# GpSimd computes the low half of every eighth expert weight unit

### What is the reference?

```python
def swiglu(h, w1, w3, w2):
    return (jax.nn.silu(h @ w1) * (h @ w3)) @ w2
...
    xb = h_ext[slot_tok].reshape(n_blocks, MOE_BLOCK, D)

    def expert_block(args):
        xblk, e = args
        return swiglu(xblk, w1[e], w3[e], w2[e])
...
D_MODEL = 1024
D_FF_EXPERT = 3584
N_EXPERTS = 8
```

### Which lines change?

In each block, units 5, 13, 21, ... 77 (10 of 84) have their low part made by GpSimd with the same subtraction. They are counted by a semaphore of their own; TensorE and the queue that loads the weights wait for the one or the other. The loader waits for TensorE's use of the unit where its second unit is one of GpSimd's.

```diff
+POOL_UNITS = list(range(5, BLOCK_UNITS, 8))
+DVE_UNITS = [m for m in range(BLOCK_UNITS) if m not in POOL_UNITS]
...
+        def expert_unit_split(eng, n, m):
+
+            if m in POOL_UNITS:
+                expert_unit_used(eng, n, m)
+            else:
+                eng.wait_ge(lo_ready, len(UNITS) + n * len(DVE_UNITS) + sum(1 for u in DVE_UNITS if u <= m))
...
-                sp.wait_ge(lo_ready, len(UNITS) + blk * BLOCK_UNITS + 2 * (m - HRING) + 2)
+                last = 2 * (m - HRING) + 1
+                if last < 0:
+                    expert_unit_split(sp, blk - 1, last + BLOCK_UNITS)
+                else:
+                    expert_unit_split(sp, blk, last)
                 half_load(m, expert)
...
-                    pe.wait_ge(lo_ready, len(UNITS) + n * BLOCK_UNITS + m + 1)
+                    if m in POOL_UNITS:
+                        pe.wait_ge(lo_ready_pool, n * len(POOL_UNITS) + POOL_UNITS.index(m) + 1)
+                    else:
+                        pe.wait_ge(lo_ready, len(UNITS) + n * len(DVE_UNITS) + DVE_UNITS.index(m) + 1)
...
             def low_unit(n, m):
+                if m in POOL_UNITS:
+                    return
                 dve.wait_ge(hi_ready, len(UNITS) + n * BLOCK_UNITS + m + 1)
...
+            def expert_lows(n, part):
+                for m in part:
+                    pool.wait_ge(hi_ready, len(UNITS) + n * BLOCK_UNITS + m + 1)
+                    i = (len(UNITS) + m) % NW
+                    src = half_slot(m // 2)[:, (m % 2) * UNIT:(m % 2 + 1) * UNIT]
+                    pool.tensor_tensor(WL[:, i, :], src, WH[:, i, :].bitcast(F32), ALU.subtract
+                                       ).then_inc(lo_ready_pool, 1)
+
+            with pool.Fori(0, NE) as e:
+                expert_lows(e, POOL_UNITS)
```

More of the change, by code:

```diff
@@ L367, in build @@
         lo_ready = sem("weights_lo_ready")
+        lo_ready_pool = sem("weights_lo_ready_pool")
         unit_done = sem("unit_done")
@@ L629, in _ @@
                 elif m >= HRING:
-                    sp.wait_ge(lo_ready, len(UNITS) + 2 * (m - HRING) + 2)
+                    expert_unit_split(sp, 0, 2 * (m - HRING) + 1)
                 half_load(m, 0)
@@ L1928, in _ @@
             pool.wait_ge(fnw_in, 16)
+            def expert_lows(n, part):
[7 more added lines that the diff above has]
+                expert_lows(e, POOL_UNITS)
+            pool.wait_ge(regs_ready, 1)
+            over = pool.value_load(regs[0:1, 0:1], min_val=0, max_val=OVER)
+            for j in range(OVER):
+                with pool.If(over > j):
+                    expert_lows(NE + j, POOL_UNITS)
 _INS = ['x', 'meta', 'rel_bias', 'norm_mix', 'w_in', 'hg_lb_logits', 'hg_norm_w', 'da_lambda', 'da_subln_w',
```

### What did one profiled run look like?

One profiled execution on the slowest core, in us unless ns is written; L12 is line 12 of the kernel. 1 busy time (PEld: TensorE's weight loads), 2 busy tenths in 40 slices (PEclk: granted clock), 3 DMA queues, 4 the chain that ended last, 5 costly groups with the idle time before them and its releaser, 6 DMA issues.

```text
span 1649.7 us, 24731 instructions
## 1 busy us (share of the span) xinstructions
PE 1566.5 (95%) x8697; PEld 1351.9 (82%) x8697; DVE 1273.2 (77%) x1531; ACT 1083.7 (66%) x1394; POOL 71.6 (4%) x51
## 2 busy tenths in 40 slices
PE   6699899999999888999999999999999999999995
PEld 5688789999888877888888888888888888888884
DVE  4379655554457747998998998998998998998995
ACT  3356544443447546887787787887887887787884
POOL 0004200000002500000000000000000000000000
PEclk9799999999999988999999999999999999999998
DMA  6522134455342178998998998998998998998960
GB/s 198 191 103 103 52 134 173 133 199 171 136 154 103 52 262 304 377 366 318 373 369 313 364 382 313 365 380 313 370 370 317 362 390 306 369 376 312 376 229 29
DMA packets 189228, 433.43 MB, mean 263 GB/s; under 512 B 6827, under 2 KB 9080, under 8 KB 189156
## 3 DMA queue, kind: packets, MB, share of 16 engines
q1 hardware_dynamic: 187456, 429.48, 71.6%
q0 software_dynamic: 1232, 2.60, 0.8%
q10 hardware_dynamic: 468, 0.40, 0.1%
HBM read 430.58 MB, written 1.87 MB: 262 GB/s over the span
## 4 chain that ended last, share of the span: by engine, by line
PE 88%; DVE 4%; DMA 3%; ACT 2%; issue 1%; DVEq 0%; ACTq 0%; POOL 0%; SPq 0%
PE bank L691 79%; DMA ring<-in_w_in_dram 3%; PE bank L964 2%; PE bank L995 1%; PE bank L1045 1%; PE bank L802 1%; PE bank L774 1%; DVE w_lo L436 1%; PE bank L680 0%; DVE tiles L1540 0%; PE bank L940 0%; PE bank L749 0%; PE bank L866 0%; ACT tiles L1187 0%; PE bank L761 0%
## 5 line engine op out<-in xcount | busy, mean ns | idle before, releaser
L1700 DVE TENSOR_TENSOR w_lo<-ring,w_hi 128x1024 fp32r<-128x1024 f32 x675 | 810.3, 1222 | 86.9 <-ACT w_hi L1339 58.8
L1339 ACT CAST w_hi<-ring 128x1024 fp32r<-128x1024 f32 x675 | 709.0, 1055 | 172.6 <-PE bank L691 171.9
L691 PE MATMUL bank<-w_hi,xg_hi 128*128 128x512 f32 x896 | 357.1, 399 | 1.6 <-DVE xg_lo L1733 1.6
L691 PE MATMUL bank<-w_lo,xg_hi 128*128 128x512 f32 x896 | 349.6, 390 | 0.0
L691 PE MATMUL bank<-w_hi,xg_lo 128*128 128x512 f32 x896 | 348.7, 389 | 0.0
L436 DVE TENSOR_TENSOR w_lo<-ring,w_hi 128x1024 fp32r<-128x1024 f32 x138 | 175.4, 1272 | 154.9 <-ACT w_hi L429 154.8
L691 PE MATMUL bank<-x_hi,w_hi 128*128 128x272 f32 x864 | 258.9, 300 | 30.7 <-DVE w_lo L436 15.9
L691 PE MATMUL bank<-x_hi,w_lo 128*128 128x272 f32 x864 | 253.6, 294 | 0.0
L691 PE MATMUL bank<-x_lo,w_hi 128*128 128x272 f32 x864 | 253.2, 293 | 0.0
L691 PEld LDWEIGHTS bank<-w_hi,xg_hi 128*128 128x128 f32 x896 | 168.3, 188 | 36.2 <-issue 3.4
L691 PEld LDWEIGHTS bank<-w_lo,xg_hi 128*128 128x128 f32 x896 | 168.2, 188 | 35.9
(11 more groups left out here) (235 smaller groups left out, 1413.7 us busy)
## 6 DMA issues: line engine op xcount, KB each, us to landing
ring<-in_moe_w_dram SPq DMA_DIRECT2D x338, 1024.0 KB, 7.1
ring<-in_w_in_dram SPq DMA_DIRECT2D x14, 2048.0 KB, 8.0
ring<-in_dense_w_dram SPq DMA_DIRECT2D x14, 2048.0 KB, 7.8
ring<-in_w_out_dram SPq DMA_DIRECT2D x4, 2048.0 KB, 7.8
ring<-in_dense_w_dram SPq DMA_DIRECT2D x2, 1536.0 KB, 7.8
ring<-in_dense_w_dram SPq DMA_DIRECT2D x2, 1024.0 KB, 5.3
tiles<-in_x_dram SPq DMA_DIRECT2D x1, 1024.0 KB, 5.6
out_dram<-u_tok SPq DMA_DIRECT2D x2, 512.0 KB, 3.8
```

The costliest lines, as they stand in the source:

```text
L691: i = pe.matmul(out, *((w, x) if w_first else (x, w)), start=start and k == 0 and p == 0, stop=stop and k == len(pairs) - 1 and p == 2)
L1339: act.copy(WH[:, (len(UNITS) + m) % NW, :], src).then_inc(hi_ready, 1)
L1700: dve.tensor_tensor(WL[:, i, :], src, WH[:, i, :].bitcast(F32), ALU.subtract).then_inc(lo_ready, 1)
```

### What were the times without the change?

| | before |
|---|---|
| median time | 1650.89 us |
| span of the profiled execution | 1649.7 us |
| TensorE (PE) busy | 1566.5 us, 95% |
| VectorE (DVE) busy | 1273.2 us, 77% |
| ScalarE (ACT) busy | 1083.7 us, 66% |
| GpSimd (POOL) busy | 71.6 us, 4% |
| chain that ended last | PE 88%, DVE 4%, DMA 3% |

### What was predicted before the run?

TensorE bounds the expert stage before; VectorE was to become the bound, 91.3 less 10.0 plus 19.7 making 101.0 us of 100, some 10 us over the stage, plus a little from TensorE's short waits: 1664 us, range 1650 to 1692.

### Did it help?

The edit hardly moved the run time (+0.3%).

The changed kernel takes 1655.24 us (median of six runs, 1654.12 to 1656.45) against 1650.24 us before (six runs, 1648.37 to 1651.26): 1.003 times as long, 95% interval 1.0018 to 1.0041. It is slower by 5.0 us. The profiled execution has a span of 1652.3 us, against 1649.7 us.

A forecast was written before the change was run, and what follows sets the result against it.

The forecast's parts named there:

- Taking work off VectorE gains nothing: Expert stage: TensorE is busy for all of 1000 to 1100 us, so relieving VectorE, busy 91.29 us, shortens nothing.
- The engines exclude each other: GpSimd's 128x1024 subtractions in the expert stage: VectorE stands still while GpSimd works on such operands, 2.40 us each.
- VectorE stands still for GpSimd's 2.40 us, eight times in 100 us: Expert stage: 8.2 units give up 10.0 us and add 19.7 us standstill, taking VectorE from 91.3 to 101.0 of 100.
- A little more from short waits of TensorE behind a GpSimd unit: Right after a GpSimd unit, only three split units stand ahead of TensorE; short waits add a little, no size given.
- the 10 us of that term: Expert stage of 1000 us: VectorE becomes the bound by about 1%, adding some 10 us.
- The rival, a ring of four that absorbs every stall: Expert stage: VectorE catches up before TensorE asks, time stays about 1651 us; chance of within 0.2% was 0.27.

### Why was the prediction right in direction and too large in size?

The kernel is 5.0 us slower because the expert stage grew by 8.6 us (998.6 to 1007.2 us) while the end of the kernel became about 3 us shorter. The cause of the 8.6 us is this: at the start of each expert block (84 weight units of 128x1024, of which ten were moved, every eighth from unit 5 on) VectorE is behind, as it has the last block's result to add. When it begins unit 4's split just before GpSimd wants unit 5, GpSimd's instruction has to wait for it and takes 3.44 us in place of 2.4, and TensorE stands still for 0.6 us; the lag goes on to units 13 and 21 and costs 0.4 us more. Seven blocks lose these 1.02 us, 7.1 of the 8.6 us. With unit 5 alone given back to VectorE the stage took 1000.1 us and the kernel 1648.89 us, 0.9992 of the time before (0.9982 to 1.0002), with nine tenths of the moved work still on GpSimd. With ten units on GpSimd and only VectorE's scatter additions cut from 512 to 64 columns the stage took 1000.4 us and the kernel 1648.45 us, and GpSimd's instruction at unit 5 took 2.41 us.

- **Taking work off VectorE gains nothing: right in the expert stage.** TensorE was busy for the whole of 1000 to 1100 us before; VectorE's busy time fell by 19.5 us (1273.2 to 1253.7) and the stage was 8.6 us longer. Behind the stage the kernel did become shorter, by 3.0 us in the profiles, and the prediction had nothing for that.
- **The engines exclude each other: right.** With a GpSimd subtraction merely added and no work taken from VectorE, VectorE's own 128x1024 subtractions went from 1222 to 1408 ns in the mean, and the kernel took 1694.74 us. In the changed kernel a VectorE split issued 1.14 us before GpSimd's end took 2.22 us, and ended 1.08 us behind it. The Trainium skill, "SBUF — State Buffer", section "Who interferes with whom", says that a VectorE instruction with two SBUF inputs contends with a GpSimd instruction that reads SBUF, and that the order of issue decides who blocks. The traces of the changed kernel agree in both orders: the 2.22 us where GpSimd was first, the 3.44 us where VectorE was. With the subtraction merely added they don't always: a GpSimd instruction then took up to 5.86 us, as VectorE subtractions issued after it ran ahead of it.
- **VectorE stands still for GpSimd's 2.40 us, eight times in 100 us, so that its work comes to 101.0 of 100 us: this step failed.** The duration was right (the shortest took 2.40 us, the mean 2.63), but the whole of it was added to VectorE's work. Measured are 1.12 us for each moved unit: 595 subtractions, in the mean 0.151 us longer, over 80 units. The rest falls into time in which VectorE has no work, since the moved unit leaves its place of about 1.36 us in VectorE's sequence empty; the profile shows 1.13 us of idle time ahead of the next subtraction. Taking 1.22 us away and adding 1.12 us leaves VectorE's load about where it was: 89.04 us of 100, against 91.29 before. With VectorE's work kept and no empty place, a GpSimd instruction of at least 1.96 us held VectorE up for 1.57 us in the mean. So in the changed kernel VectorE never became the bound, and the 10 us of that term did not come.
- **A little more from short waits of TensorE behind a GpSimd unit: this was nearly the whole loss.** The prediction gave no number for it and placed it at every unit. It comes at two of ten. The split units stand in rings of four, so that unit m can be made only when TensorE has used unit m - 4. GpSimd's instruction begins 1.17 us after TensorE's last matmul of unit m - 4 ends, when ScalarE's cast of 1.06 us is done. In the kernel before, TensorE began unit m 3.92 to 4.39 us after that end. 1.17 + 2.4 = 3.6 us fits, with 0.29 to 0.81 us to spare at units 29 and later. At unit 5 there are 4.17 us, and 1.17 + 3.44 = 4.6 us does not fit; at unit 13 there are 4.39 us, and 1.17 + 3.02 = 4.2 us does; at unit 21 there are 3.92 us, and 1.17 + 2.99 = 4.2 us does not.
- **The time.** 1664 us was forecast, 14 us above the time before, and 1655.24 us measured, inside the range of 1650 to 1692 us but with little more than a third of the forecast growth. That the direction came out right is partly luck: the term that had the number gave nothing, and the one without a number gave nearly all of the loss. The rival, a ring of four that absorbs every stall, at about 1651 us, held for eight units of ten.

The sum of the two profiled executions: before the stage 3.0 us less (one profile each, with a granted clock of 0.91 from 50 to 100 us before and 0.94 after; that this is the reason is argued, not shown), in the stage 8.6 us more, behind the last matmul 3.0 us less. That makes the 2.6 us between the spans. Without the early part it is 5.6 us, which fits the 5.0 us of the medians.

### What carries over to other kernels?

Before work is moved from VectorE to GpSimd, ask whether VectorE's work bounds anything; where TensorE never waits, that stage has nothing to gain. If it is moved, cost GpSimd's instruction as latency through the ring, its wait for VectorE's instruction included, and choose units at which VectorE is not behind: here nine of ten cost about 1.5 us of stage together, and with the tenth it was 8.6 us. A standstill of a second engine is to be set against its idle time at that very point, not added to its average load.

### What did the runs show of the hardware?

The exclusion works whole instructions at a time and either way, as above. Where VectorE has its next subtraction ready, GpSimd doesn't always come in between. With a GpSimd subtraction added and all of VectorE's work kept, one GpSimd instruction was issued at 1038.10 us, and two VectorE subtractions issued after it, at 1038.82 and 1039.96 us, took their usual 1.22 us. GpSimd ended at 1042.93 us, after 4.83 us in place of 1.96 (GpSimd and VectorE timelines; the five of the second line begin at 1036.56 us):

```profile
1038.10 4.83 POOL L1935 TENSOR_TENSOR junk<-norm_w 128x1024 f32<-128x1024 f32 x1 [9.42 <-ACT w_hi L1340]
1036.56 7.46 DVE L1702 TENSOR_TENSOR w_lo<-ring,w_hi 128x1024 fp32r<-128x1024 f32 x5
```

A VectorE copy out of PSUM was not held up: in the first layer of the kernel before, one of 128x512 into SBUF took its usual 0.72 us beside a running GpSimd product (VectorE and GpSimd timelines):

```profile
164.77 0.72 DVE L1596 COPY hgrn_states<-bank 128x512 f32<-128x512 f32 x1
164.59 1.33 POOL L1900 TENSOR_TENSOR level_operands<-tiles 128x544 f32<-128x544 f32 x1 [0.18 <-ACT tiles L1187]
```

The end of the kernel became shorter, which nobody had expected. Behind the last block VectorE stood 5.3 us ahead of its next instruction before, and 2.0 us in the changed kernel, put down to issue both times (waits of each kernel's last 25 us):

```profile
DVE stat L1851 <- issue: 5.3, 1, 5.3
```

```profile
DVE stat L1870 <- issue: 2.0, 1, 2.0
```

From the start of the last matmul to the end it was 18.7 us with no unit moved, 18.8 us with two, 17.5 us with nine and 15.8 us with ten (one profile each; with ten and the short scatter additions 15.1 us, with none moved and GpSimd's work added 18.9 us). So it is shorter where many subtractions are taken out of VectorE's program, which steps over three unused copies of the block there. What makes it shorter was not tried and stays open.
